# An attention layer in one program: the prompt's half units placed between the steps of the cache compression

### What does this kernel compute?

```
q, kc, vc, ks, vs, kw, vw, gl = split(u @ w_in)          # 16 heads of 64, 4 key/value heads
crows = concat(cache_cmp, new rows)                      # compression branch
kcmp  = rmsnorm(silu(blocks_of_32(crows_k) + pe) @ w1 @ w2)   # a block every 16 rows; vcmp likewise
o_cmp = softmax(q kcmp + bias) vcmp                      # p_cmp also picks the blocks to select
o_sel = softmax(q k_selected + bias) v_selected          # 16 of the blocks of 64 rows
o_win = softmax(q k_last_512 + bias) v_last_512
y = (g0 o_cmp + g1 o_sel + g2 o_win) @ w_out
```

### Which lines change?

- The first two programs become one. Sequences 0 to 2 are compressed first (`EARLY = 3`, now by half: `compress(k)`), then a loop over the 16 half units holds one half of a sequence's compression in each of its first 10 steps. The decode attention follows.
- The prompt's rows are compressed ahead of that loop with `cw1`, the weights of the decode compression: `rows9` holds two copies of the rows, the second shifted by one, so 16 matmuls of 128x128 weights by 64 columns take the place of 128. `w1d` and its load go. The prompt's scores on compressed keys, its values and their softmax move there too.
- Queries stay in order. Instead, keys are read backwards by the matmul (`seen - 1::-1`), values are reversed by four copies (`vR`), the strip of the bias is built the other way round; `qR`, `turn`, `gR` go.
- The tables of the bias are made during the projection; the bias is loaded into ring slots 4 and 5 after tile 12. `third` holds the half units' scores from the loop on, so the pages of late sequences have two rooms (`HOME`).
- `win_old` is sent as 8 transfers from ScalarE's queue, one in each of the first 8 steps.
- The attention output goes into `qT`, not `uT`. As `qT` lies in the last two `late` buffers, SP sends buffers 8 and 9 and four ring slots after the output projection, the other 8 and two ring slots at its start; nothing of the MoE is sent earlier. In the output projection the gains and two of the four routing sums stand between the tiles.

```diff
-    q = np.arange(256).reshape(2, 128)[:, ::-1].T
+    q = np.arange(256).reshape(2, 128).T
-    dist = 255 - np.arange(NSTRIP)
+    dist = np.arange(NSTRIP) - 127
...
+    HALVES = 2 * len(UNITS)
+    EARLY = 3
+    RING = (5, 6, 4)
...
+            HOME = (0, 1, 2, 0, 1, 0, 1, 0)
+            def whole(b):
+                return third[:] if HOME[b] == 2 else page[:, HOME[b]]
...
                 def _(sp):
                     for n in range(4, PARTS):
-                        if n == 12:
+                        if n == 8:
+                            W.send(sp, first + used_slots + 2)
                             sp.wait_ge(*normed.at(len(NORMED)))
                             sp.dma_start(O["kvT"], kvT[:]).then_inc(*out_sent.one())
                         load_part(sp, n)
-                    sp.wait_ge(*part_used.at(PARTS - 4))
-                    W.send(sp, first + used_slots + SLOTS - 2)
+                    sp.wait_ge(*part_used.at(PARTS - 6))
+                    W.send(sp, first + used_slots + 4)
+                    sp.wait_ge(*out_sent.now())
...
                 def _(dve):
+                    for u in range(HALVES + 1):
+                        if u < HALVES:
+                            add_bias(u)
+                        if u == HALVES - 1:
+                            dve.wait_ge(*added.now())
+                            for e in range(2):
+                                dve.sem_inc(*W.free[bias_slot + e].one())
+                        if u == 0:
+                            end_prompt_cmp()
+                        if u >= 1:
+                            factor(u - 1)
+                        if 2 * EARLY + u < 2 * NB:
+                            add_halves(2 * EARLY + u)
+                        if 4 <= u < 12:
+                            block_queries((u - 4) // 4, u % 4)
...
                 def _(pe):
+                    def compress_prompt():
+                        pe.wait_ge(*rows_spread.at(16))
+                        pe.wait_ge(*tables_kept.at(4))
+                        for kv in range(2):
+                            for r in range(8):
+                                mm = nc.tensor.matmul(bank[4][:, 64 + 64 * kv:128 + 64 * kv], cw1[:, kv, r].rearrange("p h e -> p (h e)"),
+                                                      rows9[kv][:, :, 2 * r::16], start=(r == 0), stop=(r == 7))
+                            mm.then_inc(*hid_filled.one())
...
+                    compress(0)
+                    pe.wait_ge(*tile_taken.at(TILES + 1))
+                    compress(1)
+                    compress_prompt()
+                    turn_new_values()
+                    for k in range(2, 2 * EARLY):
+                        compress(k)
+                        if k == 2:
+                            keys_of_prompt()
+                        if k == 3:
+                            sum_keys()
+                        for j in range(3 * (k - 2), 3 * (k - 1)):
+                            spread_root(j)
+                        if k == 3:
+                            values_of_prompt()
+                        if k == 4:
+                            prompt_cmp_scores()
+                    for u in range(HALVES + 3):
+                        if u < HALVES:
+                            prompt_scores(u)
+                        if u == 0:
+                            turn_values()
+                        if 2 * EARLY + u < 2 * NB:
+                            compress(2 * EARLY + u)
+                        if 2 <= u < HALVES + 2:
+                            turn_weights(u - 2)
+                            if u - 2 in (0, 4):
+                                turn_prompt_cmp(1 if u == 2 else 0)
+                        if u >= 3:
+                            prompt_values(u - 3)
...
                 def _(act):
+                    for u in range(HALVES + 3):
+                        if u < NB:
+                            act.dma_start(O["win_old"][u], I["win_rows"][u, 1:512]).then_inc(*window_sent.one())
+                        if u < HALVES:
+                            exps(u)
+                        if 2 * EARLY + u < 2 * NB:
+                            keep_half(2 * EARLY + u)
+                        if 2 <= u < HALVES + 2:
+                            keep(u - 2)
+                        if 2 * EARLY + u < 2 * NB:
+                            silu_half(2 * EARLY + u)
+                        if u >= 3 and (u - 3) % 4 == 3:
+                            keep_out(u - 3)
...
                 def _(sp):
-                    W.send_late(sp, range(3))
+                    W.send_late(sp, range(LATE - 2))
+                    W.send(sp, first + SLOTS)
+                    sp.wait_ge(*out_filled.at(KT))
+                    W.send_late(sp, range(LATE - 2, LATE))
                     W.send(sp, first + 4 + SLOTS)
-                    sp.wait_ge(*out_sent.now())
```

More of the change, by code:

```diff
@@ L2197, in nsa_layer @@
             used_slots = TILES // 2
[L2198 removed]
+            bias_fill = SLOTS - 2
+            bias_slot = (first + bias_fill) % SLOTS
             assert bias_slot + 1 < SLOTS
@@ L2438, in _ @@
-                    mark["cmp weights"] = c_dve.now()
                     for i in range(NB):
@@ new lines, in turn_prompt_cmp, with prompt_scores @@
+                    def turn_prompt_cmp(t):
+                        b = take(f"C{t}")
+                        pe.wait_ge(*mark[f"cmp weights {t}"])
+                        for g in range(4):
+                            mm = nc.tensor.transpose(b[:, 128 * g:128 * g + 128], p32[:, t, g].rearrange("p h c -> p (h c)"), ident)
+                        mm.then_inc(*filled.one())
+                    def prompt_scores(u):
+                        t, p, br = unit(u)
+                        if u == 0:
+                            pe.wait_ge(*c_dve.at(4))
+                        elif 2 * EARLY + u > 2 * NB:
+                            pe.wait_ge(*hidden.at(2 * NB))
+                            pe.wait_ge(*added.at(4 * (u - 2) + 2))
+                        else:
+                            pe.wait_ge(*added.at(4 * (u - 1) + 2))
+                        seen = 128 * (t + 1)
+                        for h in range(2):
+                            for g2 in range(2):
+                                rows = slice(64 * g2, 64 * g2 + 64)
+                                mm = nc.tensor.matmul(score_bank(u, g2)[:, 256 * h:256 * h + seen], qT[rows, 4 * p + 2 * (u % 2) + h, 128 * t:128 * t + 128],
+                                                      kvT[rows, 4 + 4 * br + p, seen - 1::-1], start=True, stop=True)
+                        mm.then_inc(*s_filled.one())
@@ new lines, in keep @@
+                    def keep(u):
+                        t = unit(u)[0]
+                        if u >= 2:
+                            act.wait_ge(*valued.at(u - 1))
+                        for x in range(t + 1):
+                            name = f"P{u}{x}"
+                            act.wait_ge(*filled.at(use_no[name] + 1))
+                            dst = pt[:, u % 2, x] if t else pt[:, u % 2, :, 0]
+                            nc.scalar.copy(dst, spare_bank(name)[:].rearrange("p (a c) -> p a c", a=2)).then_inc(*read.one())
@@ L2783, in _ @@
                     act.wait_ge(*tables_kept.at(1))
-                    for k in range(2 * NB):
-                        half(k)
+                    keep_half(0)
+                    keep_half(1)
+                    silu_half(0)
+                    silu_half(1)
+                    for kv in range(2):
+                        act.wait_ge(*hid_filled.at(2))
+                        nc.scalar.copy(begun[:, kv], bank[4][0:64, 64 + 64 * kv:128 + 64 * kv].rearrange("p (g c) -> p g c", g=4)).then_inc(*hid_begun.one())
```

717 lines of the change are left out of this document (338 added, 379 removed).

### Where does the old version spend its time?

The page is one execution under the profiler, slowest core; times in us unless marked ns, Lnnn a source line. Parts: engine busy times, 40 slices in busy tenths (PEclk is TensorE's granted clock), DMA queues, the critical chain, the costliest instruction groups (busy, mean ns, idle before and its releaser), DMA issues. The chain is left out here.

```text
span 1970.9 us, 28426 instructions
## 1 busy us (share of the span) xinstructions
PE 1898.9 (96%) x11011; PEld 1187.7 (60%) x11011; DVE 842.2 (43%) x2016; ACT 632.7 (32%) x1480; POOL 120.6 (6%) x100
## 2 busy tenths in 40 slices
PE   9999999999999887899999999999999999999998
PEld 7877764444778555654445887644437877764343
DVE  4699243332112338343332363333314699242332
ACT  3489121112112216321112334211113489221111
POOL 0233000000100000000000000000000233000000
PEclk9999999999999868999999999999999999999999
DMA  9888959999837887679999468599997788959998
GB/s 331 254 300 256 366 214 421 420 420 399 276 112 247 288 257 291 235 282 420 422 421 358 148 214 335 219 421 420 421 412 243 241 301 256 363 201 421 421 421 329
DMA packets 243169, 629.67 MB, mean 319 GB/s; under 512 B 14185, under 2 KB 169113, under 8 KB 193353
## 3 DMA queue, kind: packets, MB, share of 16 engines
q1 hardware_dynamic: 231176, 613.88, 82.9%
q0 software_dynamic: 2368, 8.48, 1.4%
q10 hardware_dynamic: 9472, 5.28, 0.9%
HBM read 600.39 MB, written 35.56 MB: 323 GB/s over the span
## 5 line engine op out<-in xcount | busy, mean ns | idle before, releaser
L760 PE MATMUL bank<-uT,ring 128*128 128x264 f32 x1280 | 300.8, 394 | 3.6 <-DVE s_xbc L1095 3.5
L760 PEld LDWEIGHTS bank<-uT,ring 128*128 128x128 f32 x1280 | 244.7, 194 | 53.0 <-issue 7.6
L1785 PE MATMUL bank<-late,e_room 128*64 128x512 f32 x1216 | 267.1, 594 | 0.1
L1785 PEld LDWEIGHTS bank<-late,e_room 128*64 128x64 f32 x1216 | 85.8, 137 | 170.7 <-issue 167.8
L1623 DVE TENSOR_TENSOR e_room<-e_room,bank 128x512 f32<-128x512 f32 x32 | 22.0, 687 | 366.4 <-PE bank L1785 366.4
L1785 PE MATMUL bank<-ring,e_room 128*64 128x512 f32 x768 | 169.3, 593 | 0.0
L1829 PE MATMUL bank<-late,e_room 128*64 128x512 f32 x640 | 143.5, 596 | 5.8 <-DMA late<-in_moe_w 3.0
L1958 ACT ACTIVATE e_room<-bank 128x512 f32<-128x512 f32 x32 | 19.1, 597 | 319.3 <-PE bank L1785 319.3
L857 PE MATMUL bank<-s_xbc,ring 128*128 128x264 f32 x512 | 116.4, 388 | 3.8 <-ACT s_xbc L1002 3.8
L1785 PEld LDWEIGHTS bank<-ring,e_room 128*64 128x64 f32 x768 | 54.5, 137 | 108.3 <-issue 108.3
L1636 DVE TENSOR_TENSOR xT<-xT,bank 128x512 f32<-128x512 f32 x112 | 69.4, 682 | 112.9 <-PE bank L1857 112.9
(11 more groups left out here) (552 smaller groups left out, 2544.0 us busy)
## 6 DMA issues: line engine op xcount, KB each, us to landing
late<-in_moe_w SPq DMA_DIRECT2D x232, 1024.0 KB, 18.3
ring<-in_moe_w SPq DMA_DIRECT2D x144, 1024.0 KB, 15.1
ring<-in_m_w_in SPq DMA_DIRECT2D x40, 1024.0 KB, 8.7
late<-in_ssm SPq DMA_DIRECT2D x32, 512.0 KB, 6.8
out_ssm_s<-late SPq DMA_DIRECT2D x32, 512.0 KB, 4.1
ring<-in_m_w_out SPq DMA_DIRECT2D x16, 1024.0 KB, 9.0
late<-in_cache_cmp SPq DMA_DIRECT2D x64, 256.0 KB, 4.6
ring<-in_h_w_in SPq DMA_DIRECT2D x16, 1024.0 KB, 6.5
```

Source lines behind the costliest of these rows:

```text
L760: mm = nc.tensor.matmul(bank[p % 3][:, 0:T], W.view(s, KT, 256)[:, k, c:c + 128], uT[:, k], start=(k == 0), stop=(k == KT - 1))
L1785: mm = nc.tensor.matmul(bank[b][CAP * j:CAP * j + CAP, :], xg[:, EK // 2 * h + k, CAP * j:CAP * j + CAP], rows_of(p, key)[:, k], start=(h ...
```

### What were the times without the change?

| | us |
|---|---|
| median of 3 runs | 1966.47 |
| lowest, highest | 1964.82, 1978.88 |
| profiled execution, first to last instruction | 1970.9 |
| projection | 491.5 to 576.5 |
| cache compression | 576.5 to 646.4 |
| decode attention | 646.4 to 740.5 |
| the prompt's program | 740.5 to 804.1 |
| output projection and routing | 804.1 to 850.5 |
| MoE behind it, main stream | 866 to 1046 |

### Did it help?

Run time went up by 0.58%.

| | kernel before | changed kernel |
|---|---|---|
| median, us | 1972.01 | 1982.84 |
| profiled span, us | 1970.9 | 1979.3 |
| ratio | | 1.0058, 95% interval 1.0037 to 1.0079 |

The change costs 11 us, 0.6%. The forecast was +10. (Its 1976 us stood on a median of 1966.47 from three runs; the ten runs here have 1972.01, so differences are compared.) It is the sum that came out as forecast: two of its terms were wrong by about 8 and 9 us, with opposite signs. The stages show it. Each row goes from the first matmul of a stage to the first of the next one.

The account below looks back on a forecast made before the run. Stages with different limits (TensorE in compression, VectorE in the prompt's program, page loads in decode attention) were put side by side: 9.9 - 3.4 + 4.0 - 0.5 = +10.0, so 1976 us; range 1957 to 2002, likeliest 1967 to 1986.

Parts of the forecast that it names:

- Prompt's own compression, +9.9 forecast: Moved ahead of the weave: matmuls 4.4, scores 3.75, small records 1.0, waits 1.5, less 0.8 us for a stop.
- The weave, -3.4 forecast: Five compressions plus the prompt's program, 99.5 us apart, become 96.1 woven, with eight full steps of 7.4 us.
- Pages in the weave, 0 forecast: Two page buffers suffice for late sequences: free 18 us ahead, eight issues take 5.3 us plus landing, so no cost.
- one of the signs named for that: In the changed profile, TensorE waiting for cache pages would show the forecast wrong.
- cache pages come late: Rival in the weave: three refills of two buffers each 5 us late, +15, 1991 us; chance 0.08.
- Decode attention, 0 forecast: Removing the prompt's compression there gains nothing, as page loads set the stage; it stays within 2 us of 94.
- while the page loads last as long: Condition for no gain in the decode attention; without that cover, 11.8 us would come back.
- decode attention gets shorter: Rival: TensorE's work, not page loads, sets the decode attention, so 11.8 us come back, 1964 us; chance 0.20.
- MoE's start, +4.0 forecast: At the first expert, weight parts queued behind others arrive 0 to 6 us late; 4.0 taken.
- What is late next: nothing: After the first expert's late parts no further delay, as the MoE's own stream starts when the first slot frees.
- Output projection, -0.5 forecast: Sums and gains stand between the tiles instead of behind them, saving 0.5 us (0 to 2).
- ScalarE sets the woven step: Rival in the weave: table switches take twice their row, ten steps 25.7 us longer, 2002 us; chance 0.20.

Follow-up runs that it names:

- a second queue alone: Changed kernel with only the page loads of two sequences' selected values moved from SP's to ScalarE's queue: 1976.34 us, 1.0021.
- SiLU in pairs: Changed kernel with MoE parts reordered, value copies later, window copies on GpSimd's queue, plus SiLU of two woven halves taken together every second step: 1970.68 us, 0.9997.
- both queues on top: SiLU in pairs plus the selected values' page loads of the last two sequences issued from ScalarE's queue, against the kernel before: 1961.06 us, 0.9958.

### Why was the prediction right in sum, point by point?

- **Prompt's own compression, +9.9 forecast.** From the projection to the weave it is +12.4: 84.3 + 43.3 against 81.1 and the 34.1 us of compression that the earlier trace rows leave after five sequences. The sixteen matmuls take 1.93 + 1.96 = 3.89 us (4.4 forecast). The mis-sized term is the scores: 7.01 us for 3.75, and 5.17 for 3.72 in the half behind them, since the clock fell to 0.50, and my sum had only full clock. TensorE's waits in this stretch add up to 2.6 us, where 1.5 was taken. The size differs between executions: in the profiles of the changed kernel and nine variants these scores took 3.83 to 7.01 us, and the profile before has such a fall too, 9.99 us for a sequence that otherwise takes 7.17.
- **The weave, -3.4 forecast.** It is 93.1 against 99.1 us: -6.0. Mis-sized was the count: I charged eight full steps, but the first ones have no transpositions and values yet. From 621.29 to 678.32 the eight take 5.54, 4.71, 6.03, 6.60, 13.03, 7.04, 7.47 and 6.61 us. The last three, the steady ones, have a mean of 7.04: that is TensorE's sum of 7.1, without the 0.3 that I added for two full engines waiting for each other.
- **Pages in the weave, 0 forecast.** This step failed, and one of the signs named for that came: TensorE waited for a cache page. I gave the sixth sequence's buffer 18 us; it had 13.7, from 631.6 to 645.3, as the early steps are short. That would have done, had the eight issues taken 5.3 us; beside the window's copies they took 9.7. It cost 6.4 us. The rival "cache pages come late" (0.08) named the right suspect, but took three refills for one.
- **Decode attention, 0 forecast.** This step failed: -7.7. Its mechanism, "the page loads set this stage", holds for the second half: a second queue alone takes 5.8 us off it in the changed kernel, and 9.8 in the kernel before with all of the prompt's matmuls in place (there at a clock of 0.77 instead of 0.71). What failed is "while the page loads last as long". They start 3.2 us earlier in the stage, as the matmuls ahead of them, which the change does not touch, ran at a clock of 0.92 instead of 0.79, and they are issued in 39.0 us instead of 41.5. Behind their start TensorE is busy for 17.0 us less, of which 4.5 show: most of that work was hidden, as forecast. Why the clock and the issues differ, no run separates. The rival "decode attention gets shorter" (0.20) came part of the way in size (7.7 of its 11.8), not in its reason. The stage up to the start of the 64 page loads and from there on, first in the kernel before, then in the changed one:

```profile
646.43:671.07 24.64, 23.62 (x185) 10.41 (x184) 8.08 (x8) 8.79 (x13) 1.23 (x3) 0.79 0.95 332
671.07:740.83 69.76, 55.74 (x685) 40.84 (x685) 30.44 (x97) 9.70 (x20) 1.90 (x2) 0.71 0.84 260
```

```profile
714.42:735.81 21.39, 20.37 (x184) 8.59 (x184) 7.67 (x7) 7.92 (x11) 0.00 (x0) 0.92 0.69 238
735.81:801.08 65.27, 38.75 (x335) 23.46 (x335) 18.19 (x52) 2.50 (x6) 0.00 (x0) 0.63 0.79 246
```

- **MoE's start, +4.0 forecast.** The wait of 5.24 us lies in the 0 to 6 given, and the order in SP's queue makes it. "What is late next: nothing" failed: TensorE ran at half clock behind the wait, +2.8 us for the eight pairs, and in the routing matmuls ahead of it, +2.4.
- **Output projection, -0.5 forecast.** It is +1.2 up to the logits' transposition: its first 96 matmuls take 23.30 us, where 96 of the 128 before took 21.5, since TensorE came out of the decode attention at half clock (0.95 is granted in this stretch, 1.00 before).
- **The rival "ScalarE sets the woven step" (0.20)** did not hold for the changed kernel: with 20 table loads less its weave is as long. The Trainium skill (page "ScalarE: Activation LUTs", section "What ACT_TABLE_LOAD costs") states that a switch adds a drain of about 1.38 us to the load. The trace does not show it, and the measurement decides: the load at 634.57 has no idle time in front and ends 0.02 us before the next instruction begins. Yet the margin was small, as pairs of SiLU shortened the weave by 3.7 us once the page was on time.

```profile
634.57 1.28 ACT L2992 ACT_TABLE_LOAD   x1
...
635.87 0.50 ACT L2992 ACTIVATE n_work<-n_work,late 64x252 f32<-64x252 f32 x1
```

So the total fell near the forecast by luck: the decode attention gave back 7.7 us that were not forecast, and the MoE's start and the output projection took 8.7 more than was.

### What carries over to other kernels?

When a stage is put over another one, ask for each queue what now stands in front of the next urgent transfer: six weight parts ahead of the first expert's and a bulk copy beside page loads held TensorE up for 8.0 and 6.4 us here, half clock behind the waits included, together more than the whole loss of 11. A gain in one stage is kept only if the next one is not set by a queue that starts at its own pace; SiLU in pairs gave 3.7 us that the page loads took back, until a second queue issued some of them. Count with the clock too: the wait of 5.24 us was followed by 2.8 us of loss in the matmuls behind it, that of 3.78 by 2.6.

### What did the runs show of the hardware that was not expected?

- An issue on SP's queue, 0.33 us by itself, takes up to 3.62 us while copies within device memory from ScalarE's queue are under way, and the pages land in 6.1 us (median), where they take 4.2 with the copies moved away. The next 32 page loads, in the second half of the weave, take 21.5 us to issue without copies, 35.1 with them from ScalarE's queue, 40.9 from GpSimd's.
- The granted clock fell to 0.50 ahead of the weave in the changed kernel and in its variants, with a wait of 1.29 us and with one of 0.44, with 64 records of 16 columns and with 8. In two profiles (SiLU in pairs, and both queues on top) it fell only as the scores ended, which took 3.86 and 3.83 us. Which of the activities before it lets it fall is open; no profile of the changed kernel or its variants held it at 1.00 up to the weave.
